# One weight ring carried across neighbouring stages, with the next stage's first two tiles prepared at the end of the one before

## The diff under test

The dense stages no longer have a ring each. One ring serves in_e, out_e and in_o, a second serves rwkv_out to ffn2. A stage that has a successor on the same ring loads and splits the successor's first two weight tiles after its own last two products have been finished; the successor skips them. This is done for out_e, in_o, out_o (prepared in rwkv_out), ffn1, in_2 and ffn2. out_2, which follows attention, still loads and splits its own, since attention uses the ring's raw slots for its scores (sm) and the unused columns of xT for w_uk.

```diff
-        def in_turn(n_tiles, prepare, finish):
-            for m in range(min(2, n_tiles)):
-                prepare(m)
+        def in_turn(n_tiles, prepare, finish, primed=False, following=None):
+            if not primed:
+                for m in range(2):
+                    prepare(m)
             yield
             for m in range(n_tiles):
                 if m + 2 < n_tiles:
                     prepare(m + 2)
                 finish(m)
+                if m + 2 >= n_tiles and following:
+                    prepare(m + 2)
                 yield
+        def load_following(ring, sp, n_tiles, following):
+            for m in range(2 if following else 0):
+                ring.load(sp, n_tiles // 2, m, following[m])
...
@@ combine_stage (out_e, out_o, out_2)
-                ring = Weights(ctx, name, KD)
                         for i, (gi, m) in enumerate(items):
-                            ring.load(sp, i // 2, i % 2, w_dram[m])
+                            if i >= 2 or not primed:
+                                ring.load(sp, i // 2, i % 2, w_dram[m])
                             if i == 1:
                                 head.on_sp(sp)
+                        load_following(ring, sp, n_items, following)
...
@@ rwkv_out_stage
+                        load_following(ring, sp, 0, following)
                         for j in range(JB):
                             for n, src in ((BON, bonus_o[j]), (GZ, gate_o[j])):
...
+                        for m in range(2):
+                            ring.cut_low(dve, 0, m)
                         for c, (t, w) in enumerate(MAIN_CHUNKS):
                             dve.wait_ge(std_done.h, std_done.base + c + 1)
...
+                        for m in range(2):
+                            ring.cut_high(act, 0, m)
                         act.wait_ge(heads_summed.h, heads_summed.base + JB)
...
@@ ffn_stage
+                            if g < 2:
+                                continue
...
+                        load_following(ring, sp, n_tiles, following)
...
@@ attention
-                uk = sb(mixer, "at_uk", [P, 4, P])
+                def uk(n):
+                    return xT[:, n // 2, SEQ + n % 2 * P:SEQ + n % 2 * P + P]
-                sm = sb(mixer, "at_sm", [P, 2, SEQ])
+                sm = ring.raw[:, :].rearrange("p s k t -> p s (k t)")
```

More of the change, by code:

```diff
@@ L594, in end, with combine_stage @@
                     pool_step.base += n * KD
-        def combine_stage(name, w_dram, rhs, chunks, groups, update, squares, norm, cut=Cut):
+        def combine_stage(name, ring, w_dram, rhs, chunks, groups, update, squares, norm, primed, following, cut=Cut):
             items = [(gi, m) for gi in range(len(groups)) for m in range(KD)]
@@ L619, in finish @@
                                 totals.square(act, gi, m)
-                        steps = in_turn(n_items, lambda i: ring.cut_high(act, i // 2, i % 2), finish)
+                        steps = in_turn(n_items, lambda i: ring.cut_high(act, i // 2, i % 2), finish, primed, following)
                         head.lead_act(act)
@@ L640, in finish @@
                                 totals.add(dve, gi, m)
-                        steps = in_turn(n_items, lambda i: ring.cut_low(dve, i // 2, i % 2), finish)
+                        steps = in_turn(n_items, lambda i: ring.cut_low(dve, i // 2, i % 2), finish, primed, following)
                         head.lead_dve(dve)
@@ L689, in deepnorm_update, with in_e_stage @@
             return nc.vector.scalar_tensor_tensor(x, x, alpha, PS[:, at:at + w], ALU.mult, ALU.add)
-        def in_e_stage(parts, head):
+        def in_e_stage(ring, parts, head, following):
             U, ZA, VB, GC, GB, ZB = range(6)
@@ L723, in in_e_stage @@
             with ExitStack() as ctx:
-                ring = Weights(ctx, "in_e", KD)
                 pad = sb(ctx, "pool_pad", [P, PW])
@@ L829, in finish @@
                                 act.dma_start(y_out[JB + i], yb).then_inc(yb_stored.h, 16)
-                        steps = in_turn(n_tiles, lambda m: ring.cut_high(act, m // 2, m % 2), finish)
+                        steps = in_turn(n_tiles, lambda m: ring.cut_high(act, m // 2, m % 2), finish, False, following)
                         head.lead_act(act)
@@ L921, in matvec @@
                             dve.wait_ge(rest_done.h, rest_done.base + r + 1)
-                        steps = in_turn(n_tiles, lambda m: ring.cut_low(dve, m // 2, m % 2), finish)
+                        steps = in_turn(n_tiles, lambda m: ring.cut_low(dve, m // 2, m % 2), finish, False, following)
                         head.lead_dve(dve)
@@ L1832, in scan_stage, with rwkv_out_stage @@
             o_ready.base += 4 * MAIN_TURNS
-        def rwkv_out_stage(yT):
+        def rwkv_out_stage(yT, ring, following):
             OF, OB, BON, GZ = range(4)
@@ L1951, in rwkv_out_stage, with in_o_order, in_o_stage @@
             rows_scaled.base += 2 * JB
-        def in_o_stage(parts, head):
+        def in_o_order():
             P1_AT, P2_AT, ZC_AT, ZD_AT = 20, 24, 16, 28
+            tiles = [(at + j, kind, j) for j in range(JB) for at, kind in ((P2_AT, "gate"), (P1_AT, "conv"))]
+            tiles += [(n, "plain", n % JB) for n in range(16)]
+            return tiles + [(ZC_AT + j, "silu", j) for j in range(JB)] + [(ZD_AT + j, "out", j) for j in range(JB)]
+        def in_o_stage(ring, parts, head):
             HALF_TAPS = 15
@@ L1959, in in_o_stage @@
             TAPS_A_TILE = 6
-            tiles = [(at + j, kind, j) for j in range(JB) for at, kind in ((P2_AT, "gate"), (P1_AT, "conv"))]
-            tiles += [(n, "plain", n % JB) for n in range(16)]
-            tiles += [(ZC_AT + j, "silu", j) for j in range(JB)] + [(ZD_AT + j, "out", j) for j in range(JB)]
+            tiles = in_o_order()
             n_tiles = len(tiles)
@@ L1979, in in_o_stage @@
             with ExitStack() as ctx:
-                ring = Weights(ctx, "in_o", KD)
                 stage = sb(ctx, "in_o_stage", [P, 2, T])
@@ L1989, in _ @@
                     def _(sp):
-                        for m in range(n_tiles):
+                        for m in range(2, n_tiles):
                             ring.load(sp, m // 2, m % 2, A["in_o"][tiles[m][0]])
@@ L2056, in finish @@
                             act.dma_start(dst, stage[:, s, 0:span(m)]).then_inc(stored[s].h, 16)
-                        steps = in_turn(n_tiles, lambda m: ring.cut_high(act, m // 2, m % 2), finish)
+                        steps = in_turn(n_tiles, lambda m: ring.cut_high(act, m // 2, m % 2), finish, True)
                         head.lead_act(act)
@@ L2126, in finish @@
                                 nc.vector.tensor_tensor(x, x, cv[:, j, :], ALU.mult).then_inc(y_ready.h, 1)
-                        steps = in_turn(n_tiles, lambda m: ring.cut_low(dve, m // 2, m % 2), finish)
+                        steps = in_turn(n_tiles, lambda m: ring.cut_low(dve, m // 2, m % 2), finish, True)
                         head.lead_dve(dve)
@@ L2170, in in_o_stage, with ffn_stage @@
             y_ready.base += JB
-        def ffn_stage(name, w_up, w_down, head, norm, is_last):
+        def ffn_stage(name, ring, w_up, w_down, head, norm, is_last, following):
             PIECES = [(0, 8), (8, 8), (16, 6)]
@@ L2195, in kt_of @@
             def kt_of(g):
+                if g >= n_tiles:
+                    return KD
                 kind, p = tiles[g][0:2]
@@ L2300, in finish @@
                                 high_part(hv(hid.high, m // 2), gate[b]).then_inc(high_ready.h, 1)
-                        steps = in_turn(n_tiles, lambda g: ring.cut_high(act, g // 2, g % 2, kt_of(g)), finish)
+                        steps = in_turn(n_tiles, lambda g: ring.cut_high(act, g // 2, g % 2, kt_of(g)), finish, True, following)
                         head.lead_act(act)
@@ L2345, in finish @@
                                 low_part(hv(hid.low, m // 2), gate[b], hv(hid.high, m // 2)).then_inc(stored[b].h, 1)
-                        steps = in_turn(n_tiles, lambda g: ring.cut_low(dve, g // 2, g % 2, kt_of(g)), finish)
+                        steps = in_turn(n_tiles, lambda g: ring.cut_low(dve, g // 2, g % 2, kt_of(g)), finish, True, following)
                         head.lead_dve(dve)
@@ L2366, in ffn_stage, with mixer_stage @@
                 totals.end()
-        def mixer_stage(mT, head):
+        def mixer_stage(mT, ring, head):
             NQ, NH = SEQ // P, 8
@@ L2457, in mixer_stage @@
                     head.place(ctx, parts)
-                    ring = Weights(ctx, "in_2", KD)
                     vz = sb(ctx, "gmlp_v", [P, 4, SEQ])
@@ L2494, in _ @@
                             for m in range(n_tiles):
-                                ring.load(sp, m // 2, m % 2, A["w_in"][tiles[m][1]])
+                                if m >= 2:
+                                    ring.load(sp, m // 2, m % 2, A["w_in"][tiles[m][1]])
                                 if m == 2:
@@ L2697, in scale_mix @@
```

(32 more changed lines are left out.)

## The computation

```python
# first block, even layer: modulate -> in_e -> pooling, short convolution -> out_e
y = even_mix(modulate(x, norm_e, sh, sc), in_e, out_e, ...); x = x + gt * y
# first block, odd layer: modulate -> in_o -> rwkv scan, convolution -> out_o
u, r, k, v, zc, p1, p2, zd = split(h @ in_o, 8)
x = x + gt * (odd_merge(rwkv_branch(u, r, k, v, ...), zc, p1, p2, zd, ..., out_o))
x = rmsnorm(x, final_g)
# second block
x = layernorm(alpha * x + 0.5 * (silu(x @ ffn1_w1) * (x @ ffn1_w3)) @ ffn1_w2, ln1)
m = concat([sparse_attention(x @ w_in ...), gated_mlp(x @ w_in ...)]) @ w_out
x = layernorm(alpha * x + m, ln2)
x = layernorm(alpha * x + 0.5 * (silu(x @ ffn2_w1) * (x @ ffn2_w3)) @ ffn2_w2, ln3)
```

## The kernel as it stood

| what | before |
|---|---|
| median of three runs | 4121.08 us |
| the profiled execution: its own time, its span | 4119.39 us, 4117.3 us |
| PE busy | 3582.8 us (87%) |
| DVE busy, ACT busy | 1924.8 us (47%), 1135.2 us (28%) |
| mean granted TensorE clock | 0.946 |
| PE idle ahead of the first product of out_e, in_o, out_o, ffn1, out_2 | 19.0, 8.8, 12.2, 9.0, 9.0 us |
| out_e: first weight DMA issued, first activation split begun | 465.79, 476.97 us |
| rwkv_out: idle of ACT ahead of its square root | 0.67 us |
| 512 KB weight tile, issue to landing (median) | 3.5 us |

### One profiled run, no edit

One profiled execution on the slowest core, in us unless ns is written; L12 is line 12 of the kernel. 1 busy time (PEld: TensorE's weight loads), 2 busy tenths in 40 slices (PEclk: granted clock), 3 DMA queues, 4 the chain that ended last, 5 costly groups with the idle time before them and its releaser, 6 DMA issues. The chain is left out here.

```text
span 4117.3 us, 67491 instructions
## 1 busy us (share of the span) xinstructions
PE 3582.8 (87%) x30260; PEld 2871.7 (70%) x30260; DVE 1924.8 (47%) x2773; ACT 1135.2 (28%) x1702; POOL 75.9 (2%) x85
## 2 busy tenths in 40 slices
PE   1999799998757777769999999989778899999998
PEld 1888677886236666737888888767556668888885
DVE  6565456543755565545322222467785462222225
ACT  2211221013523443323211111235464331111113
POOL 0000000000000000000000000020000020000000
PEclk9999899999769999979999999999889999999999
DMA  4233311222652122132111111211000111111112
GB/s 171 90 102 117 120 57 46 87 92 90 234 175 65 45 70 75 44 127 82 45 51 47 51 47 52 62 53 41 6 1 1 62 51 52 46 52 47 51 43 91
DMA packets 146015, 292.25 MB, mean 71 GB/s; under 512 B 8592, under 2 KB 83856, under 8 KB 145472
## 3 DMA queue, kind: packets, MB, share of 16 engines
q1 hardware_dynamic: 124672, 233.73, 18.2%
q10 hardware_dynamic: 21056, 54.22, 3.5%
HBM read 234.67 MB, written 52.99 MB: 70 GB/s over the span
## 5 line engine op out<-in xcount | busy, mean ns | idle before, releaser
L303 DVE TENSOR_TENSOR ffn_wl<-ffn_raw,ffn_wh 128x1024 fp32r<-128x1024 f32 (+1 forms) x152 | 177.5, 1169 | 1017.6 <-ACT ffn_wh L300 1017.6
L335 PE MATMUL PS<-ffn_x_high,ffn_wh 128*128 128x512 f32 x1408 | 550.2, 391 | 15.5 <-DVE ffn_x_low L303 9.0
L336 PE MATMUL PS<-ffn_x_low,ffn_wh 128*128 128x512 f32 x1408 | 549.3, 390 | 0.0
L337 PE MATMUL PS<-ffn_x_high,ffn_wl 128*128 128x512 f32 x1408 | 549.1, 390 | 0.0
L300 ACT ACTIVATE ffn_wh<-ffn_raw 128x1024 fp32r<-128x1024 f32 (+1 forms) x152 | 153.8, 1014 | 1061.9 <-PE PS L337 1057.9
L335 PEld LDWEIGHTS PS<-ffn_x_high,ffn_wh 128*128 128x128 f32 x1408 | 265.1, 188 | 74.5 <-issue 12.5
L337 PEld LDWEIGHTS PS<-ffn_x_high,ffn_wl 128*128 128x128 f32 x1408 | 265.2, 188 | 55.3
L336 PEld LDWEIGHTS PS<-ffn_x_low,ffn_wh 128*128 128x128 f32 x1408 | 265.2, 188 | 54.8
L335 PE MATMUL PS<-ffn_hid_high,ffn_wh 128*128 128x512 f32 x704 | 276.0, 392 | 2.6 <-DVE ffn_wl L303 2.6
L337 PE MATMUL PS<-ffn_hid_high,ffn_wl 128*128 128x512 f32 x704 | 273.9, 389 | 0.0
L336 PE MATMUL PS<-ffn_hid_low,ffn_wh 128*128 128x512 f32 x704 | 273.9, 389 | 0.0
(11 more groups left out here) (416 smaller groups left out, 6404.6 us busy)
## 6 DMA issues: line engine op xcount, KB each, us to landing
ffn_raw<-in_ffn_up SPq DMA_DIRECT2D x88, 512.0 KB, 3.5
norm_e_t<-in_ada SPq DMA_DIRECT2D x32, 512.0 KB, 4.3
in_o_raw<-in_in_o SPq DMA_DIRECT2D x32, 512.0 KB, 3.5
ffn_raw<-in_ffn_down SPq DMA_DIRECT2D x32, 512.0 KB, 3.5
scan_tin<-scan_in SPq DMA_DIRECT2D x10, 1536.0 KB, 10.2
scan_in<-um ACTq DMA_DIRECT2D x20, 641.0 KB, 5.1
in_e_raw<-in_in_e SPq DMA_DIRECT2D x24, 512.0 KB, 3.6
ffn_raw<-in_ffn_down SPq DMA_DIRECT2D x32, 384.0 KB, 3.2
```

What stands on the lines that cost most here:

```text
L303: return nc.vector.tensor_tensor(out, x, high.bitcast(fp32), ALU.subtract)
L335: nc.tensor.matmul(out, wh, xh, start=k == 0, stop=False)
L336: nc.tensor.matmul(out, wh, xl, start=False, stop=False)
L337: last = nc.tensor.matmul(out, wl, xh, start=False, stop=k == kt - 1)
```

## On the chip

The edit hardly moved the run time (-0.26%).

| | before | changed |
|---|---|---|
| median, eight runs each | 4116.6 us | 4107.2 us |
| lowest, highest | 4113.68, 4122.92 | 4101.08, 4110.86 |
| ratio, 95% interval | | 0.9974 (0.9964 to 0.9983) |
| profiled execution: span | 4117.3 us | 4106.4 us |
| mean granted TensorE clock | 0.946 | 0.945 |

The kernel became faster by 0.26%: 10.7 us of 4116.6 by the ratio, 7.0 to 14.8 by its interval. Forecast was 4102 us with 4095 to 4110; the time lies inside, with a little over half of the 19 us that were summed up.

What follows compares the result with a forecast made beforehand. TensorE was taken to set the pace inside dense stages, with gains only at six stage starts. Terms of 4.9 + 5 + 1.1 + 5.2 + 3, about 19 us saved, gave 4102 us, range 4095 to 4110.

Steps and rivals of the forecast that it cites:

- The stage starts: At six stage starts, weight loads and splits leave the chain ahead of the first activation parts: about 19 us gained.
- The price of the late splits: Added splits delay rwkv_out's square root by 1.4 us and ffn1's start, at out_o's end, by about 1.4 us.
- the added splits hide behind TensorE's last sums: At the starts of ffn2 and in_2, added splits cost nothing behind the last sums: 2.6 us gained each.
- The gain should stay: After the six starts VectorE's chain or TensorE itself sets the pace, so the summed 19 us should remain.
- The rival of a lower granted clock: TensorE, resting less, gets half a per cent less clock: 18 us lost, about 4130 us; chance of slower 0.02.

## Afterwards

### Why the prediction was right in direction and range, and what took nearly half of the sum

**The stage starts, predicted 19 us: right as a sum.** The prediction summed what leaves the chain at six stage starts when their first two weight tiles are loaded and split earlier. Four traces have the tiles early (the changed kernel and three variants with padding) and four don't (the kernel before, two variants of it, and one with shared rings but nothing early). Means of the stretches from one stage's first low part to the next one's:

| stretch | not early | early | gained | predicted |
|---|---|---|---|---|
| in_e to out_e | 385.4 us | 382.8 us | 2.7 | 3 |
| out_e to in_o | 127.9 | 126.2 | 1.7 | 1.1 |
| rwkv_out's first step to out_o | 51.6 | 46.5 | 5.2 | 4.9 |
| out_o to ffn1 | 102.9 | 98.0 | 5.0 | 5 |
| ffn1 to its last sum | 733.8 | 735.0 | -1.2 | 0 |
| ffn1's last sum to in_2 | 15.4 | 13.7 | 1.6 | 2.6 |
| out_2 to ffn2 | 114.7 | 112.0 | 2.8 | 2.6 |

The sum is 17.8 us. The first row is the loosest: without early tiles it runs from 383.6 to 386.5 us, with them from 381.2 to 384.4, and TensorE's wait at out_e fell only from 19.0 to 17.2. The main cause of the faster kernel is this: TensorE's wait at the start of out_o fell from 12.2 to 5.8 us and at the start of ffn1 from 9.0 to 3.4, because no weight DMA and no weight split stand between the end of one stage and the first activation parts of the next. With shared rings but nothing loaded early the kernel took 1.0014 (1.0003 to 1.0025) of the time before, with the early tiles 0.9974 (0.9964 to 0.9983): 0.40%, some 16 us, apart.

**The price of the late splits: near at out_o, missed at ffn1.** The prediction charged 1.4 us in rwkv_out and 1.4 at the end of out_o, where ScalarE or VectorE had little or no slack. In rwkv_out 3.2 us pass from the end of ScalarE's last row scaling to its square root, where it was 2.0: 1.2 us. At the end of out_o the square root starts 3.1 us after the last square does, where it was 2.1: 1.0 us. For the end of ffn1 it said that the added splits hide behind TensorE's last sums. They don't: VectorE had been busy without a gap with the early norm, one low split of 1.22 us stands ahead of the last update, and the last sums come 1.2 us later in all four traces with early tiles. In the mean of the traces this seam gained 0.4 us, not 2.6. Not all of the rest is the split's. Between the last sums and in_2's first low part the mean granted clock was 0.89 in three traces without early tiles and 0.86 in the changed kernel's, and between these the stretch from ffn1's first low part to in_2's is 1.1 to 1.4 us shorter; in the other three with early tiles the clock was 0.64 there, and the stretch 1.5 us longer than in the changed kernel. Whether TensorE's longer wait ahead of its last sums (2.66 us, where it was 1.52) brings the low clock, these few traces can't say, since one without early tiles has a clock of 0.79 and takes some 1.4 us longer than its like, too.

**"The gain should stay": the step that failed.** The prediction held that behind the starts the stages run as before. One did not. The shared ring replaced in_2's own, which changed the distance between weights and activations in a partition of SBUF from a multiple of 1024 bytes to 608 over one. The step of in_2's matmuls rose from 0.2267 to 0.2333 us at a granted clock of 0.99 to 1.00, and the stage took 260.3 us instead of 256.8. It is shown by three runs: the kernel before with nothing but in_2's ring, and what lies behind it, moved by 32 bytes has the long step (261.2 us) and takes 1.0014 (1.0005 to 1.0023) of the time; the changed kernel with 416 bytes of padding, which restores the multiple of 1024, has the short step (257.4 us) and takes 0.9965 (0.9951 to 0.9978); with 160 bytes, a multiple of 256, it has the short step as well (257.0). My first idea, that the start of each tensor should lie on a multiple of 64 bytes, fell when 32 bytes that did this left the stage at 260.4 us.

**What is left.** 17.8 less 3.5 is 14.3 us, inside the interval of 7.0 to 14.8 though near its end. The measured times say rather less for the starts and more for the step. Where in_2 has the long step, the two kernels with early tiles took 0.9974 and 0.9978 of the time before, the two without them 1.0014 each: some 15 to 16 us. Where it has the short one, they took 0.9965 with early tiles against 1, 14.4 us. The long step cost 5.8 us without early tiles (1.0014, interval 1.2 to 10.3) and 4 to 5 with them, though there the intervals overlap; 768 products of in_2, each 0.0067 us later, would be 5.1. Some 15 less some 5 is the 10.7 that was measured. Why the stage times of the traces give 17.8 and 3.5 instead is open, and their scatter is of that size: the span from in_o's first low part to rwkv_out's first step was between 1188.4 and 1197.1 us in eight traces, attention from its first matmul to its first maximum between 19.2 and 25.7, by when the low clock ended, and the span from the last sums of ffn2 to the end 25.1 in five traces and 26.8 in three, where the mean granted clock in its first 12 us was 0.86 instead of 1.00. These three have early tiles, and the 1.7 us are not in the 17.8. The Trainium skill says (TensorE: Matmul & The Clock Gate, What's actually happening) that the number of matmuls which the same kernel runs at the low clock differs from run to run; the traces of attention agree, with 21.7 and 25.7 us for the same code.

**The rival of a lower granted clock** (4130 us) did not come: 0.946 before, 0.945 after. Shorter rests at six starts changed nothing that the mean clock shows, though at the end of ffn1 and at the end of ffn2 it was lower in three of the four traces with early tiles each, as said above.

**The number.** 4102 us was worked out from a kernel before at 4121.08, the median of three runs; in eight it was 4116.6. Taken from there, the sum of 19 would have given 4098, and with as wide a range about it, 4091 to 4106, the measured 4107.2 would have lain outside. So the forecast's closeness is in part luck: a before that was measured high hid part of the costs that the sum didn't have.

### What to carry to other kernels

Weights that don't depend on the stage before are worth loading and splitting ahead of the boundary when the first products wait for the same two engines; price each boundary by who has slack at its end, since a split put ahead of the last update on an engine without idle time is paid in full. When a change moves tensors, compare the step of unchanged matmuls before and after, stage by stage: here a padding of 160 bytes ahead of one stage's tensors took 3.3 us off that stage (260.3 to 257.0). A distance of a multiple of 256 bytes between matmul operands that are read together is a thing to try, and so is putting small scratch tensors behind the large ones.

### What the runs showed of the hardware that was not expected

The step between 128x128 by 512-column fp32r matmuls with a weight load each was 0.2267 us when stationary and moving operands lay a multiple of 256 bytes apart per partition (distances over a multiple of 1024: 0 and 768), and 0.2333 us (0.2328 at 640) at 32, 608 and 640, in eight traces without an exception. The mean granted clock over the middle of the stage with both steps (30 to 160 us from its first low part) was between 0.97 and 1.00, and not lower where the step was long (0.99 to 1.00). Whether it is the high or the low part that clashes, and what other distances do, was not tried. The Trainium skill (TensorE: Matmul & The Clock Gate, Wait — 56ns, not 53.3ns?) states 215.7 ns from one to the next of back-to-back matmuls of 512 columns at the full clock; both steps here are longer, and this kernel's measured ones decide. The Trainium skill also says (SBUF — State Buffer, Operand start alignment) that an operand may start at any multiple of its element size; all placements here keep to that, and the two steps show that being allowed isn't being equally fast.
